# Feed-forward of a two-layer decoder trunk: first products as seven block products per pair of row tiles and token half, hidden rows through memory

## Chip, cores and metric

One core of a Trainium2 chip runs the whole inference step as one program. The metric is the device time of one execution in microseconds, from the first to the last instruction.

## What is computed

Each of the two layers ends with a SwiGLU feed-forward, behind the mixer's output projection and a layer norm. The part of the reference that matters:

```
D_MODEL = 1024                          # 8 row tiles of 128 (KT)
D_FF = -(-8 * D_MODEL // (3 * 256)) * 256   # 2816: 22 row tiles of 128 (FT)

def _post_block(x, mix, w1, w3, w2, g1, b1, g2, b2):
    x = _layer_norm(ALPHA * x + mix.astype(x.dtype), g1, b1)
    ff = (jax.nn.silu(x @ w1) * (x @ w3)) @ w2
    return _layer_norm(ALPHA * x + ff, g2, b2)
```

There are 1024 prompt and 32 sample tokens, so T is 1056 columns. Everything is held transposed: features on partitions, tokens along the columns.

## The kernel before

Every 32-bit operand of a large product is split into a rounded high part and the low remainder, and a product tile is three matmuls (high by high, high by low, low by high). The first products take one of the 22 hidden row tiles at a time, its w1 and w3 tile, over three token chunks of 352 columns and all eight row tiles of the input: 3 x 8 x 2 x 3 matmuls. ScalarE takes the silu of the one half, VectorE multiplies it by the other, and both split the result into the hidden row's high and low part, which stay on the chip. After two hidden tiles (a pair) their products with w2 for the pair before are run and added to the residual, so that first and second products alternate pair by pair, eleven pairs in all. The last pair is taken with the one before it in token parts of 384, 384 and 288, so that the closing layer norm can follow part by part. In the same stage, ahead of this, run the output projection and the first layer norm. Elsewhere in the program the first projection (tile names `pe_...`) already multiplies by blocks of 264 columns.

Of the kernel before, what the change touches and what calls it, by code (L numbers as in the profile page):

```python
# [22 lines left out]
P = 128  # L23
# [5 lines left out]
NCH = 3  # L29
# [734 lines left out]
def project_and_feed(nc, k, name, oT, w_out, row, w13, w2, out=None):  # L764
# [3 lines left out]
    PAIRS = FT // 2  # L768
    LAST = PAIRS - 1
    FIRST = [(0, 0), (0, 1), (1, 0), (1, 1), (0, 2), (1, 2)]  # L770
    with Stage(nc, name) as st:
        low = st.sb("x_low", [P, KT, T], F32R)
        with Stage(nc, name + "_aside0") as tmp:
            over_high = tmp.sb("s", [P, KT, T])
        high = st.sb("x_high", [P, KT, T], F32R)
        with Stage(nc, name + "_raw") as tmp:
            raw13 = tmp.sb("13", [P, 2, KT, P])
        late_high = st.sb("late_high", [P, 2, KT, P], F32R)
        PARTS = (384, 384, T - 768)
        sums, rstd = st.sb("sums", [P, PARTS[0]]), st.sb("rstd", [P, PARTS[0]])  # L780
        eps = st.sb("eps", [P, 1])
        first13 = st.sb("w13_first", [P, 2, 2, KT, P], F32R)
        with Stage(nc, name + "_aside") as tmp:
            aside13 = tmp.sb("s", [P, 4 * KT * P])
        second13 = st.sb("w13_second", [P, 2, 2, KT, P], F32R)
        W13 = first13, second13
        with Stage(nc, name + "_out") as tmp:
            wo = [tmp.sb(n, [P, KT, KT, P], F32R) for n in ("w_high", "w_low")]
        h = [st.sb("h_" + n, [P, 2, 2, T], F32R) for n in ("high", "low")]
        with Stage(nc, name + "_aside2") as tmp:  # L790
            aside2 = tmp.sb("s", [P, 4 * KT * P])
        W2 = [st.sb("w2_" + n, [P, 2, KT, P], F32R) for n in ("high", "low")]
        with Stage(nc, name + "_raw_") as tmp:
            raw2 = tmp.sb("2", [P, 2, KT, P])
        late_low = st.sb("late_low", [P, 2, KT, P], F32R)
        S, G = st.sb("silu", [P, 2, PARTS[0]]), st.sb("gated", [P, 2, PARTS[0]])
        up, down = st.ps("up", [P, 2, NCH, 512]), st.ps("down", [P, 2, 512])
        (wo_high, wo_split, xo_high, xo_split, o_product, o_added) = map(
            st.sem, ("wo_high", "wo_split", "xo_high", "xo_split", "o_product", "o_added"))
        (added_up, summed, mean_of, centred, squared, squares_up, var_of, root, inverse, scaled, done, stored) = map(  # L800
            st.sem, ("added_up", "summed", "mean_of", "centred", "squared", "squares_up", "var_of", "root", "inverse", "scaled",
                     "done", "stored"))
        (w13_loaded, w2_loaded, w13_high, w13_split, w2_high, w2_split, x_high, x_split, gate, value, activated, gated, h_high,
         h_split, product, added) = map(st.sem, ("w13_loaded", "w2_loaded", "w13_high", "w13_split", "w2_high", "w2_split",
                                                 "x_high", "x_split", "gate", "value", "activated", "gated", "h_high",
                                                 "h_split", "product", "added"))
        wo_loaded = st.slots("wo_loaded")
        cols = lambda c: slice(c * CH, (c + 1) * CH)
        part = lambda c: slice(sum(PARTS[:c]), sum(PARTS[:c + 1]))
        of = lambda j: cols(j) if j < NCH else part(j - NCH)  # L810
        size = lambda j: CH if j < NCH else PARTS[j - NCH]
        outs = KT * NCH
        n_w = KT * P
        aside = {1: aside2, 0: aside13}
        spare = lambda j: aside[1 if j == NCH - 1 else 0]

        def squares(j):
            return spare(j)[:, 0:KT * CH].rearrange("p (n t) -> p n t", n=KT) if j < NCH else oT[:, :, of(j)]

        def square_sums(j):  # L820
            return spare(j)[:, 3 * n_w:3 * n_w + CH] if j < NCH else over_high[:, 0, of(j)]

        X_high = lambda n, c: high[:, n, of(c)]
        X_low = lambda n, c: low[:, n, of(c)]
        x = lambda j: k.xT[:, :, of(j)]
        wide = lambda a, kts=KT: a[:, None, :].to_broadcast([P, kts, a.shape[-1]])

        def stats(j):

            bank = {0: 0, 1: 1, NCH: 1, NCH + 1: 0, NCH + 2: 1}  # L830
            w = size(j)
            return (down[:, 0, 0:w], down[:, 1, 0:w]) if j == NCH - 1 else (up[:, 0, bank[j], 0:w], up[:, 1, bank[j], 0:w])

        def middle(eng, step):

            step(eng, 1, 1)
            with eng.Fori(1, PAIRS // 2) as n:
                for v in range(2):
                    step(eng, 2 * n + v, v)

        with nc.Block() as block:
            @block.sync
            def _(sp):
                for m in range(KT):
                    if m >= 2:
                        sp.wait_ge(wo_split, m - 1)
                    sp.dma_start(raw13[:, m % 2], w_out[m]).then_inc(wo_loaded[m % 2], 16)

                def load13(f, wait=True):
                    if wait:  # L850
                        sp.wait_ge(w13_split, f)
                    sp.dma_start(raw13[:], w13[f]).then_inc(w13_loaded, 16)

                sp.wait_ge(wo_split, KT)
                load13(0, wait=False)
                load13(1)
                for v in range(2):
                    load13(2 + v)
                sp.wait_ge(o_product, outs)
                sp.dma_start(raw2[:], w2[0]).then_inc(w2_loaded, 16)  # L860

                def step(sp, i, slot):
                    for v in range(2):
                        load13(2 * i + 2 + v)
                    sp.wait_ge(w2_split, i)
                    sp.dma_start(raw2[:], w2[i]).then_inc(w2_loaded, 16)

                middle(sp, step)
                sp.wait_ge(w2_split, LAST)
                sp.dma_start(raw2[:], w2[LAST]).then_inc(w2_loaded, 16)  # L870
                if out is not None:
                    for c in range(NCH):
                        sp.wait_ge(done, (NCH + c + 1) * KT)
                        sp.dma_start(out[:, :, of(NCH + c)].rearrange("m p t -> p m t"), x(NCH + c)).then_inc(stored, 16)
                    sp.wait_ge(stored, 16 * NCH)

            @block.tensor
            def _(pe):
                def mean(j):
                    pe.wait_ge(summed, j + 1)  # L880
                    pe.matmul(stats(j)[0], k.mean_w[:], sums[:, 0:size(j)], start=True, stop=True).then_inc(mean_of, 1)

                def variance(j):
                    pe.wait_ge(squares_up, j + 1)
                    pe.matmul(stats(j)[1], k.mean_w[:], square_sums(j), start=True, stop=True).then_inc(var_of, 1)

                for c in range(NCH):
                    for m in range(KT):
                        n = c * KT + m
                        if c == 0:  # L890
                            pe.wait_ge(wo_split, m + 1)
                        if m == 0:
                            pe.wait_ge(xo_split, c + 1)
                        if n >= 2:
                            pe.wait_ge(o_added, n - 1)
                        multiply(pe, down[:, n % 2, 0:CH], lambda q: (wo[0][:, m, q], wo[1][:, m, q]),
                                 lambda q: (X_high(q, c), X_low(q, c)), KT).then_inc(o_product, 1)
                        if c and m == 1:
                            mean(c - 1)
                        if c and m == 4:  # L900
                            variance(c - 1)

                def half(f_slot, c, bank, h, sem):
                    multiply(pe, up[:, h, bank, 0:size(c)], lambda n: (W13[f_slot][:, 0, h, n], W13[f_slot][:, 1, h, n]),
                             lambda n: (X_high(n, c), X_low(n, c)), KT).then_inc(sem, 1)

                for s, (f, c) in enumerate(FIRST):
                    pe.wait_ge(w13_split, f + 1)
                    pe.wait_ge(x_split, c + 1)
                    if s >= NCH:  # L910
                        pe.wait_ge(h_split, s - NCH + 1)
                    half(f, c, s % NCH, 0, gate)
                    if s == 0:
                        pe.wait_ge(o_added, outs)
                        mean(NCH - 1)
                    half(f, c, s % NCH, 1, value)
                    if s == 1:
                        variance(NCH - 1)

                def make(f, u):  # L920
                    pe.wait_ge(w13_split, f + 1)
                    for c in range(NCH):
                        pe.wait_ge(h_split, f * NCH + c - NCH + 1)
# [2356 lines left out]
```

## Time and profile before

| | |
|---|---|
| time, median of 3 runs | 3281.7 us (3278.9 to 3282.09) |
| the profiled execution's own time / its span | 3278.6 us / 3276.0 us |
| TensorE matmuls | 2955.2 us busy (90%), 19939 instructions |
| TensorE weight loads | 2674.6 us busy (82%) |
| VectorE | 1791.1 us busy (55%) |
| ScalarE | 958.3 us busy (29%) |
| mean granted TensorE clock | 0.936 |
| six groups of the first products (`f_up`) | x1056 matmuls each, 340.3 to 347.7 us busy, mean 322 to 329 ns |
| loads of a w1 and w3 tile (`f_raw`, 1024 KB) | 44 issues, 4.8 us to landing |

Matmuls are pipelined: a row's mean duration overlaps the next one's, so the time that a matmul costs is the distance between two starts. "Releaser" is what ended an idle time. The two feed-forward stages carry tile names that begin with `f_`.

### The profile page before, as it was taken

How to read it: one execution, taken by the hardware profiler on the slowest of the kernel's cores; microseconds unless marked ns; L12 is line 12 of the kernel's file. 1: busy time of each engine (PE TensorE's matmuls, PEld its weight loads, DVE VectorE, ACT ScalarE, POOL GpSimd, SP SyncE). 2: the span in 40 equal slices, each digit the busy share in tenths (PEclk: the TensorE clock that was granted, in tenths of full speed). 3: DMA queues.
4: the chain of work that ended last, by engine and by line, in shares of the span. 5: the costliest groups of instructions: out<-in, count | busy, mean ns of one | idle time of the engine just before them, and what ended most of it. 6: DMA issues, size and time to landing. Idle time of an engine off the chain costs nothing. (4 is left out here: it accounts for less than half of the span.)

```text
span 3276.0 us, 50062 instructions
## 1 busy us (share of the span) xinstructions
PE 2955.2 (90%) x19939; PEld 2674.6 (82%) x19939; DVE 1791.1 (55%) x3359; ACT 958.3 (29%) x1778; POOL 321.9 (10%) x281
## 2 busy tenths in 40 slices
PE   8998899969899999999996975678799999999996
PEld 7997466638799999999995953645599999999995
DVE  7885388737465334444345339887364344433345
ACT  5554166632433000000003116646332000000003
POOL 0000100005000000000000624744000000000000
PEclk9999899975799999999998977889899999999998
DMA  5655210041211111111100412301211111111101
GB/s 205 201 180 183 67 40 2 1 152 41 87 35 50 65 39 39 38 51 38 64 14 13 125 62 64 112 27 38 69 38 65 39 39 40 52 39 40 65 14 53
DMA packets 81722, 211.82 MB, mean 65 GB/s; under 512 B 13128, under 2 KB 44008, under 8 KB 72676
## 3 DMA queue, kind: packets, MB, share of 16 engines
q1 hardware_dynamic: 78100, 196.39, 17.4%
q0 software_dynamic: 1936, 9.38, 1.1%
q8 instruction: 144, 2.36, 0.3%
q10 hardware_dynamic: 1488, 3.24, 0.3%
q14 instruction: 54, 0.44, 0.0%
HBM read 177.97 MB, written 35.36 MB: 65 GB/s over the span
## 5 line engine op out<-in xcount | busy, mean ns | idle before, releaser
L176 PE MATMUL f_up<-f_x_high,f_w_first 128*128 128x352 f32 (+2 forms) x1056 | 347.7, 329 | 13.8 <-issue 13.8
L178 PE MATMUL f_up<-f_x_high,f_w_first 128*128 128x352 f32 (+2 forms) x1056 | 344.7, 326 | 0.0
L176 PE MATMUL f_up<-f_x_high,f_w_second 128*128 128x352 f32 (+2 forms) x1056 | 344.4, 326 | 0.0
L178 PE MATMUL f_up<-f_x_high,f_w_second 128*128 128x352 f32 (+2 forms) x1056 | 342.6, 324 | 0.0
L177 PE MATMUL f_up<-f_x_low,f_w_first 128*128 128x352 f32 (+2 forms) x1056 | 342.3, 324 | 0.0
L177 PE MATMUL f_up<-f_x_low,f_w_second 128*128 128x352 f32 (+2 forms) x1056 | 340.3, 322 | 0.0
L1228 DVE TENSOR_TENSOR f_gated<-f_silu,f_up 128x352 f32<-128x352 f32 x108 | 56.3, 521 | 506.1 <-PE f_up L178 506.1
L176 PE MATMUL f_down<-f_h_high,f_w_high 128*128 128x352 f32 (+2 forms) x960 | 313.3, 326 | 15.5 <-issue 7.3
L177 PE MATMUL f_down<-f_h_low,f_w_high 128*128 128x352 f32 (+2 forms) x960 | 309.8, 323 | 0.0
L178 PE MATMUL f_down<-f_h_high,f_w_low 128*128 128x352 f32 (+2 forms) x960 | 309.6, 322 | 0.0
L1242 DVE TENSOR_TENSOR xT_sb<-xT_sb,f_down 128x352 f32<-128x352 f32 x384 | 198.6, 521 | 160.7 <-PE f_down L178 160.7
L1054 ACT ACTIVATE f_silu<-f_up 128x352 f32<-128x352 f32 x108 | 50.3, 465 | 681.5 <-PE f_up L178 681.5
L176 PEld LDWEIGHTS f_up<-f_x_high,f_w_first 128*128 128x128 f32 x1056 | 200.9, 190 | 15.9 <-issue 15.2
L176 PEld LDWEIGHTS f_down<-f_h_high,f_w_high 128*128 128x128 f32 x960 | 180.7, 188 | 25.4 <-issue 10.2
L177 PEld LDWEIGHTS f_up<-f_x_low,f_w_first 128*128 128x128 f32 x1056 | 200.2, 190 | 0.7
L176 PEld LDWEIGHTS f_up<-f_x_high,f_w_second 128*128 128x128 f32 x1056 | 199.6, 189 | 0.2
L178 PEld LDWEIGHTS f_up<-f_x_high,f_w_first 128*128 128x128 f32 x1056 | 199.4, 189 | 0.0
L177 PEld LDWEIGHTS f_up<-f_x_low,f_w_second 128*128 128x128 f32 x1056 | 198.9, 188 | 0.2
L178 PEld LDWEIGHTS f_up<-f_x_high,f_w_second 128*128 128x128 f32 x1056 | 197.9, 187 | 0.0
L1058 ACT ACTIVATE f_h_high<-f_gated 128x352 fp32r<-128x352 f32 x108 | 53.8, 498 | 442.3 <-DVE f_gated L1228 442.3
L178 PEld LDWEIGHTS f_down<-f_h_high,f_w_low 128*128 128x128 f32 x960 | 180.9, 188 | 0.0
L177 PEld LDWEIGHTS f_down<-f_h_low,f_w_high 128*128 128x128 f32 x960 | 180.9, 188 | 0.0
(540 smaller groups left out, 6576.0 us busy)
## 6 DMA issues: line engine op xcount, KB each, us to landing
f_raw<-w SPq DMA_DIRECT2D x44, 1024.0 KB, 4.8
pe_raw<-w_in_e SPq DMA_DIRECT2D x54, 512.0 KB, 4.4
f_raw__2<-w SPq DMA_DIRECT2D x22, 1024.0 KB
pe<-pe_y SPq DMA_DIRECT2D x54, 264.0 KB, 2.5
odd_oT<-w_in_o SPq DMA_DIRECT2D x18, 512.0 KB, 4.0
po<-po_y SPq DMA_DIRECT2D x8, 528.0 KB, 2.9
pages_kv<-cache_cmp SPq DMA_DIRECT2D x32, 128.0 KB, 3.4
pages_kv<-cache_slc SPq DMA_DIRECT2D x32, 128.0 KB, 2.1
```

The source lines that it names most:

```text
L176: pe.matmul(out, wh, xh, start=n == 0, stop=False)
L177: pe.matmul(out, wh, xl, start=False, stop=False)
L178: return pe.matmul(out, wl, xh, start=False, stop=n == depth - 1)
L1054: act.activation(S[:, n % 2, 0:CH], up[:, 0, c, 0:CH], ACT.Silu).then_inc(activated, 1)
L1058: act.activation(h[0][:, slot, n // NCH, cols(c)], G[:, n % 2, 0:CH], ACT.Copy).then_inc(h_high, 1)
L1228: dve.tensor_tensor(out=G[:, n % 2, 0:CH], in0=S[:, n % 2, 0:CH], in1=up[:, 1, c, 0:CH], op=ALU.mult).then_inc(gated, 1)
L1242: ins = dve.tensor_tensor(out=xm, in0=xm, in1=down[:, n % 2, 0:CH], op=ALU.add)
```

## The change

The first products of 18 of the 22 hidden tiles are done in seven block products instead of eight: the input's eight row tiles are two blocks of four (`KQ`), the tokens two halves of 528 columns, each of two quarters of 264 (`QUART`), and the w1 and w3 tiles are the two output rows. Sums and differences of weight blocks and of input blocks are made on VectorE, rounded and split like any operand, and the seven products are combined by ScalarE copies, VectorE adds and accumulation in PSUM. The first four tiles are done directly, in 264-column products, one half at the start and the other at the end (`plain`). The hidden row is stored to memory and read back in a second phase, which multiplies by w2 in groups of pairs (one, two, two, two pairs, then four pairs for each token part). The output projection goes over four quarters instead of three chunks, and so does the first layer norm. The unit loops are unrolled, where a hardware loop ran over the pairs before.

```
--- before.py
+++ after.py
...
-    PAIRS = FT // 2
-    LAST = PAIRS - 1
-    FIRST = [(0, 0), (0, 1), (1, 0), (1, 1), (0, 2), (1, 2)]
+    DIRECT, RING = 4, 5
+    A, B, C = range(3)
+    BANK = (A, C, A, B, A, C, A)
+    ORDER = (1, 0, 2, 3, 4, 5, 6)
+    QUARTERS = 4
+    visits = [*range(FT), *range(1, DIRECT), 0]
+    V = len(visits)
+    plain = lambda v: v < DIRECT or v == V - 1
+    halves_of = lambda v: (0,) if v < DIRECT else (0, 1) if v < FT else (1,)
+    units = [(v, half) for v in range(V) for half in halves_of(v)]
+    U = len(units)
+    units_of = lambda v: [u for u in range(U) if units[u][0] == v]
+    is_plain = lambda u: plain(units[u][0])
+    scheme = lambda u: sum(not is_plain(t) for t in range(u))
+    products = []
+    for v in range(V):
+        if plain(v):
+            products += [(u, r) for u in units_of(v) for r in range(8)]
+        else:
+            products += [(u, p) for p in ORDER for u in units_of(v)]
+    N = len(products)
+    weights = [(v, p) for v in range(V) for p in (range(4) if plain(v) else ORDER)]
...
+    pair_order = [*range(DIRECT // 2, FT // 2), *range(DIRECT // 2)]
+    GROUPS = ((0,), (1, 2), (3, 4), (5, 6))
+    PARTS = (384, 384, T - 768)
+    outs = KT * NCH
+    B_BANK = (6, 7, 4, 5)
+    passes = [(0, (7, 8)), (0, (9, 10)), (1, (7, 8, 9, 10)), (2, (7, 8, 9, 10))]
...
+    hidden = nc.dram_tensor(name + "_hidden", [FT, P, T], F32, kind="Internal").ap()
...
+        def x_source(x):
+            if x >= B12:
+                return block(x - B12, 0, 1)
+            half, p = divmod(x, PRODUCTS)
+            return {0: block(half, 0, 0), 3: block(half, 1, 0), 5: block(half, 1, 1)}.get(p, x_sum_of(x))
+        def weight_source(v, p):
+            r = raws[v % 2]
+            if plain(v):
+                return r[:, p // 2, p % 2 * KQ:(p % 2 + 1) * KQ]
+            return (r[:, 0, 0:KQ], sums[:, 0], sums[:, 1], r[:, 0, KQ:KT], r[:, 1, 0:KQ], sums[:, 1], r[:, 1, KQ:KT])[p]
...
+                def store(u):
+                    v, half = units[u]
+                    sp.wait_ge(gated, gate_at[u, 1])
+                    sp.dma_start(hidden[visits[v]][:, half * HALF:(half + 1) * HALF], G[:, u % 2]).then_inc(h_stored[u % 2], 16)
+                def load2(i):
+                    if i == 0:
+                        sp.wait_ge(product, first_free)
+                    elif i == 1:
+                        sp.wait_ge(product, N)
+                    else:
+                        sp.wait_ge(w2_split, 2 * (i - 1))
+                    sp.dma_start(raw2[i % 2][:], w2[pair_order[i]]).then_inc(w2_loaded[i % 2], 16)
+                def load_hidden(i, u):
+                    for parity in range(2):
+                        sp.wait_ge(h_stored[parity], 16 * ((u - parity) // 2 + 1))
+                    if i:
+                        sp.wait_ge(h_split, 2 * i)
+                    f = 2 * pair_order[i]
+                    sp.dma_start(h_raw[:], hidden[f:f + 2].rearrange("f p t -> p f t")).then_inc(h_loaded, 16)
...
+                for n, (u, p) in enumerate(products):
+                    v, s = units[u][0], u % 2
+                    g, xo = weight_of(u, p), operand_of(u, p)
+                    pe.wait_ge(w_split, g + 1)
+                    pe.wait_ge(x_split, rank[xo] + 1)
+                    if is_plain(u):
+                        begins, ends = p % 2 == 0, p % 2 == 1
+                        bank = 3 * s + p // 2 % 3
+                        if p == 0 and u >= 2:
+                            pe.wait_ge(gated, gate_at[u - 2, 1])
+                        if p == 0 and u == 1:
+                            pe.wait_ge(o_added, QUARTERS * KT)
+                        if p == 6:
+                            pe.wait_ge(activated, silu_at[u, 0])
+                    else:
+                        begins, ends = p in (0, 1, 3), True
+                        bank, t = 3 * s + BANK[p], scheme(u)
+                        if begins and is_plain(u - 2):
+                            pe.wait_ge(gated, gate_at[u - 2, 1])
+                        elif p == 0:
+                            pe.wait_ge(gated, gate_at[u - 2, 0])
+                        elif p == 1:
+                            pe.wait_ge(sum_two, t - 1)
+                        elif p == 3:
+                            pe.wait_ge(sum_one, t - 1)
+                        if p == 2:
+                            pe.wait_ge(one_up, t + 1)
+                        elif p == 4:
+                            pe.wait_ge(two_up, t + 1)
+                        elif p == 5:
+                            pe.wait_ge(five_up, t + 1)
+                        elif p == 6:
+                            pe.wait_ge(sum_five, t + 1)
+                    to = acc[:, bank, 0:QUART]
+                    for t in range(KQ):
+                        wh, wl = W[:, g % RING, 0, t], W[:, g % RING, 1, t]
+                        xh, xl = x_high_of(xo)[:, t], x_low_of(xo)[:, t]
+                        pe.matmul(to, wh, xh, start=begins and t == 0, stop=False, skip_group_check=True)
+                        pe.matmul(to, wh, xl, start=False, stop=False, skip_group_check=True)
+                        mm = pe.matmul(to, wl, xh, start=False, stop=ends and t == KQ - 1, skip_group_check=True)
+                    mm.then_inc(product, 1)
...
+                def second(n, m, columns, where, pairs):
+                    if n == 2:
+                        pe.wait_ge(gated, gate_at[U - 1, 1])
+                    if n >= 4:
+                        pe.wait_ge(added, n - 3)
+                    multiply(pe, acc[:, B_BANK[n % 4], 0:columns],
+                             lambda t: (W2[slot(pairs[t // 2])][:, 0, t % 2, m], W2[slot(pairs[t // 2])][:, 1, t % 2, m]),
+                             lambda t: (H[slot(pairs[t // 2])][:, 0, t % 2, where], H[slot(pairs[t // 2])][:, 1, t % 2, where]),
+                             2 * len(pairs)).then_inc(down, 1)
+                for a, pairs in enumerate(GROUPS):
+                    pe.wait_ge(w2_split, 2 * (pairs[-1] + 1))
+                    pe.wait_ge(h_split, 2 * (pairs[-1] + 1))
+                    for i in range(outs):
+                        m, c = divmod(i, NCH)
+                        second(a * outs + i, m, CH, cols(c), pairs)
...
+                for n in range(N + 1):
+                    if n:
+                        u, p = products[n - 1]
+                        t, s, to = scheme(u), u % 2, acc[:, 3 * (u % 2):3 * (u % 2) + 3, 0:QUART]
+                        if not is_plain(u) and p in (0, 1, 2):
+                            act.wait_ge(product, n)
+                            if p == 1:
+                                act.wait_ge(gated, gate_at[u - 2, 1])
+                                act.activation(Y[:, s, 1, QUART:HALF], to[:, C], ACT.Copy).then_inc(five_up, 1)
+                            elif p == 0:
+                                act.activation(kept[:, s, 0], to[:, A], ACT.Copy).then_inc(one_up, 1)
+                            else:
+                                act.activation(kept[:, s, 1], to[:, A], ACT.Copy).then_inc(two_up, 1)
+                    if n in silu_of:
+                        u, q = silu_of[n]
+                        s = u % 2
+                        if is_plain(u):
+                            act.wait_ge(product, n)
+                            if q == 0 and u >= 2:
+                                act.wait_ge(gated, gate_at[u - 2, 1])
+                            act.activation(kept[:, s, q], acc[:, 3 * s + 2 * q, 0:QUART], ACT.Silu).then_inc(activated, 1)
+                        else:
+                            act.wait_ge(sum_two if q else sum_one, scheme(u) + 1)
+                            y = Y[:, s, 0, q * QUART:(q + 1) * QUART]
+                            act.activation(y, y, ACT.Silu).then_inc(activated, 1)
...
+                def sum_w(g):
+                    if g >= len(weights) or plain(weights[g][0]) or weights[g][1] not in (1, 2, 4, 5):
+                        return
+                    v, p = weights[g]
+                    r = raws[v % 2]
+                    if p == 1:
+                        dve.wait_ge(w_loaded[v % 2], 16 * (v // 2 + 1))
+                        out_, a, b, op = sums[:, 0], r[:, 1, 0:KQ], r[:, 1, KQ:KT], ALU.add
+                    elif p == 2:
+                        out_, a, b, op = sums[:, 1], sums[:, 0], r[:, 0, 0:KQ], ALU.subtract
+                    elif p == 4:
+                        out_, a, b, op = r[:, 1, 0:KQ], r[:, 0, 0:KQ], r[:, 1, 0:KQ], ALU.subtract
+                    else:
+                        out_, a, b, op = sums[:, 1], r[:, 0, KQ:KT], sums[:, 1], ALU.subtract
...
+                    dve.tensor_tensor(out=out_, in0=a, in1=b, op=op).then_inc(w_summed, 1)
+                def sum_x(x):
...
+                    if p == 1:
+                        a, b, op = block(half, 0, 1), block(half, 0, 0), ALU.subtract
+                    elif p == 4:
+                        a, b, op = block(half, 1, 1), block(half, 0, 1), ALU.subtract
+                    elif p == 2:
+                        a, b, op = x_sum_of(half * PRODUCTS + 4), block(half, 0, 0), ALU.add
+                    else:
+                        a, b, op = block(half, 1, 0), x_sum_of(half * PRODUCTS + 2), ALU.subtract
+                    dve.tensor_tensor(out=x_sum_of(x), in0=a, in1=b, op=op).then_inc(x_summed, 1)
...
+                for n in range(N + 2):
+                    if 0 < n <= N:
+                        u, p = products[n - 1]
+                        t, s, to = scheme(u), u % 2, acc[:, 3 * (u % 2):3 * (u % 2) + 3, 0:QUART]
+                        if not is_plain(u) and p in (3, 4, 5):
+                            dve.wait_ge(product, n)
+                            if p == 3:
+                                dve.wait_ge(one_up, t + 1)
+                                dve.tensor_tensor(out=Y[:, s, 0, 0:QUART], in0=kept[:, s, 0], in1=to[:, B], op=ALU.add).then_inc(sum_one, 1)
+                            elif p == 4:
+                                dve.wait_ge(five_up, t + 1)
+                                y = Y[:, s, 1, QUART:HALF]
+                                dve.tensor_tensor(out=y, in0=y, in1=to[:, A], op=ALU.add).then_inc(sum_five, 1)
+                            else:
+                                dve.wait_ge(two_up, t + 1)
+                                dve.tensor_tensor(out=Y[:, s, 0, QUART:HALF], in0=kept[:, s, 1], in1=to[:, C], op=ALU.add).then_inc(sum_two, 1)
+                    for u, q in gate_of.get(n, ()):
+                        s = u % 2
+                        to = G[:, s, q * QUART:(q + 1) * QUART]
+                        dve.wait_ge(activated, silu_at[u, q])
+                        if q == 0 and u >= 2:
+                            dve.wait_ge(h_stored[s], 16 * (u // 2))
+                        if is_plain(u):
+                            dve.wait_ge(product, n)
+                            dve.tensor_tensor(out=to, in0=kept[:, s, q], in1=acc[:, 3 * s + (0 if q else 1), 0:QUART], op=ALU.mult).then_inc(gated, 1)
+                        elif q == 0:
+                            dve.wait_ge(product, n)
+                            dve.tensor_tensor(out=to, in0=Y[:, s, 0, 0:QUART], in1=acc[:, 3 * s + A, 0:QUART], op=ALU.mult).then_inc(gated, 1)
                         else:
+                            dve.wait_ge(sum_five, scheme(u) + 1)
+                            dve.tensor_tensor(out=to, in0=Y[:, s, 0, QUART:HALF], in1=Y[:, s, 1, QUART:HALF], op=ALU.mult).then_inc(gated, 1)
+                    for g in due(n):
+                        sum_w(g + 2)
+                        rest_w(g)
...
```

## Rows read from the trace of the kernel before

**Rows 1.** Windows: stretch, length; busy PE, PEld, DVE, ACT, POOL; clock; DMA share; GB/s.
```profile
20.00:220.00 200.00, 191.08 (x1554) 190.35 (x1553) 168.25 (x275) 112.24 (x216) 3.91 (x8) 0.98 0.55 183
...
983.00:1700.00 717.00, 709.58 (x4340) 705.54 (x4339) 305.55 (x418) 75.84 (x139) 0.00 (x0) 1.00 0.12 45
```
**Rows 2.** Timeline of TensorE: two starts twenty matmuls apart, in either shape.
```profile
99.83 0.28 PE L563 MATMUL pe_acc<-pe_x_more,pe_w_high 128*128 128x264 f32 x1
...
102.24 0.28 PE L565 MATMUL pe_acc<-pe_x_more,pe_w_low 128*128 128x264 f32 x1
...
1199.76 0.32 PE L177 MATMUL f_up<-f_x_low,f_w_first 128*128 128x352 f32 x1
...
1203.00 0.32 PE L176 MATMUL f_up<-f_x_high,f_w_second 128*128 128x352 f32 x1
```
**Rows 3.** Tile views of `f_out_w_high` and `pe_acc`: duration ns min/median/max.
```profile
L1086 DVE TENSOR_TENSOR f_out_w_low<-f_raw,f_out_w_high x16: 1216/1219/1226, 883.8 to 2372.5; 128x1024 fp32r<-128x1024 f32 x16
...
L579 ACT ACTIVATE pe_one<-pe_acc x28: 372/391/392, 15.3 to 297.0; 128x264 f32<-128x264 f32 x28
...
L665 DVE TENSOR_TENSOR pe_y<-pe_y,pe_acc x26: 420/422/428, 35.1 to 292.7; 128x264 f32<-128x264 f32 x26
```

More of the change, by code:

```diff
@@ new lines, in project_and_feed @@
+    scheme = lambda u: sum(not is_plain(t) for t in range(u))
[7 more added lines that the diff above has]
+    weights = [(v, p) for v in range(V) for p in (range(4) if plain(v) else ORDER)]
+    weight_at = {vp: n for n, vp in enumerate(weights)}
+    last_weight = lambda v: weight_at[v, 3 if plain(v) else 6]
@@ new lines, in weight_of, with operand_of @@
+    def weight_of(u, p):
+        v = units[u][0]
+        return weight_at[v, (p // 2 % 2) * 2 + p % 2] if plain(v) else weight_at[v, p]
+    B12 = 2 * PRODUCTS
+    def operand_of(u, p):
+        half = units[u][1]
+        if is_plain(u):
+            quarter, rows = p // 4, p % 2
+            return B12 + half if quarter and not rows else half * PRODUCTS + (5 if quarter else 3 if rows else 0)
+        return half * PRODUCTS + p
+    freed = [max(n + 1 for n, (u, p) in enumerate(products) if weight_of(u, p) == g) for g in range(len(weights))]
@@ new lines, in project_and_feed @@
+    x_freed = {x: max(n + 1 for n, (u, p) in enumerate(products) if operand_of(u, p) == x) for x in range(B12 + 2)}
+    first_free = max(x_freed[x] for x in (*range(PRODUCTS), B12))
+    x_order = [0, 3, 5, B12, 1, 4, 2, 6, 8, 7, 9, 10, 11, 13, 12, B12 + 1]
+    rank = {x: n for n, x in enumerate(x_order)}
+    x_sum_count = {1: 1, 4: 2, 2: 3, 6: 4, 8: 5, 11: 6, 9: 7, 13: 8}
+    silu_of, gate_of = {}, {}
+    for n, (u, p) in enumerate(products):
+        if is_plain(u):
+            if p in (1, 5):
+                silu_of[n + 1] = (u, p // 4)
+            if p in (3, 7):
+                gate_of.setdefault(n + 1, []).append((u, p // 4))
+        else:
+            if p in (4, 6):
+                silu_of[n + 1] = (u, p // 2 - 2)
+            if p == 6:
+                gate_of.setdefault(n + 1, []).insert(0, (u, 0))
+                gate_of.setdefault(n + 2, []).append((u, 1))
@@ new lines, in project_and_feed @@
+    silu_at = {uq: n + 1 for n, uq in enumerate(silu_of[at] for at in sorted(silu_of))}
+    gate_at = {uq: n + 1 for n, uq in enumerate(uq for at in sorted(gate_of) for uq in gate_of[at])}
+    w_sum_count = lambda v, p: 4 * sum(not plain(t) for t in range(v)) + {1: 1, 2: 2, 4: 3, 5: 4}[p]
+    due = lambda n: [g for g in range(4, len(weights)) if (freed[g - RING] if g >= RING else 0) == n]
+    TAIL = first_free
+    X_SUM = ((5, 1), (6, 4), (8, 2), (9, 6), (17, 8), (19, 11), (21, 9), (22, 13))
@@ L803, in project_and_feed @@
[L803 to L807, printed above, removed]
+                     "done", "y_stored"))
@@ L834, in middle, with x_high_of, x_low_of @@
[L834 to L842, printed above, removed]
+        o_cols = lambda q: quarter(q % 2)
+        LAST_LN = QUARTERS + NCH - 1
+        def x_high_of(x):
+            return late[:, 0] if x > B12 else X[1][:, 5, 0] if x == B12 else X[x // PRODUCTS][:, x % PRODUCTS, 0]
+        def x_low_of(x):
+            return late[:, 1] if x > B12 else X[1][:, 5, 1] if x == B12 else X[x // PRODUCTS][:, x % PRODUCTS, 1]
@@ L843, in _, with x_place_free @@
+        def x_place_free(eng, x):
+            if x < PRODUCTS:
+                eng.wait_ge(xo_split, QUARTERS)
+                eng.wait_ge(o_product, 2 * KT)
+            else:
+                eng.wait_ge(o_product, QUARTERS * KT)
+            if x == 12:
+                eng.wait_ge(product, x_freed[B12])
+            if x > B12:
+                eng.wait_ge(product, first_free)
+        slot = lambda i: i % 4
+        with nc.Block() as block_:
+            @block_.sync
             def _(sp):
@@ L859, in _ @@
[L859 to L870, printed above, removed]
+                    sp.dma_start(wo_raw[:, m % 2], w_out[m]).then_inc(wo_loaded[m % 2], 16)
@@ new lines, in _ @@
+                load13(0)
+                load13(1)
+                for v in range(V):
+                    if v + 2 < V:
+                        load13(v + 2)
+                    if v == FT:
+                        load2(0)
+                        load_hidden(0, units_of(v - 1)[-1])
+                    for u in units_of(v):
+                        store(u)
+                load_hidden(1, units_of(FT - 1)[-1])
+                load2(1)
+                for i in range(2, len(pair_order)):
+                    load2(i)
+                    load_hidden(i, U - 1)
@@ L880, in mean @@
                     pe.wait_ge(summed, j + 1)
-                    pe.matmul(stats(j)[0], k.mean_w[:], sums[:, 0:size(j)], start=True, stop=True).then_inc(mean_of, 1)
+                    pe.matmul(mean_bank(j), k.mean_w[:], statistic(j), start=True, stop=True).then_inc(mean_of, 1)
                 def variance(j):
                     pe.wait_ge(squares_up, j + 1)
-                    pe.matmul(stats(j)[1], k.mean_w[:], square_sums(j), start=True, stop=True).then_inc(var_of, 1)
-                for c in range(NCH):
+                    pe.matmul(var_bank(j), k.mean_w[:], statistic(j), start=True, stop=True).then_inc(var_of, 1)
@@ new lines, in _ @@
+                for n, (u, p) in enumerate(products):
+                    v, s = units[u][0], u % 2
[9 more added lines that the diff above has]
+                            pe.wait_ge(o_added, QUARTERS * KT)
+                        if p == 6:
+                            pe.wait_ge(activated, silu_at[u, 0])
[26 more added lines that the diff above has]
+                    mm.then_inc(product, 1)
+                    if n == 3:
+                        mean(QUARTERS - 1)
+                    if n == 9:
+                        variance(QUARTERS - 1)
@@ new lines, in _ @@
+                for a, pairs in enumerate(GROUPS):
[4 more added lines that the diff above has]
+                        second(a * outs + i, m, CH, cols(c), pairs)
+                for t, (c, pairs) in enumerate(passes):
+                    pe.wait_ge(w2_split, 2 * (pairs[-1] + 1))
+                    pe.wait_ge(h_split, 2 * (pairs[-1] + 1))
+                    for m in range(KT):
+                        second(pass_at(t) + m, m, PARTS[c], part(c), pairs)
@@ L898, in _ @@
                         if c and m == 1:
[L899 removed]
+                            mean(QUARTERS + c - 1)
                         if c and m == 4:
[L901 to L918, printed above, removed]
@@ L937, in step @@
-                def step(pe, i, slot):
-                    make(2 * i, 0)
-                    make(2 * i + 1, 1)
-                    use(i - 1, 1 - slot, first=isinstance(i, int) and i == 1)
-                middle(pe, step)
-                def weights(f, m):
-                    if f < 2:
-                        return W2[0][:, f, m], W2[1][:, f, m]
-                    return late_high[:, f - 2, m], late_low[:, f - 2, m]
-                def hidden(f, c):
-                    slot = (LAST - 1 + f // 2) % 2
-                    return h[0][:, slot, f % 2, part(c)], h[1][:, slot, f % 2, part(c)]
@@ new lines, in affine, with round_w @@
+                        act.activation(xk, xk, ACT.Identity, bias=k.lnp[:, ln, 1, kt:kt + 1],
+                                       scale=k.lnp[:, ln, 0, kt:kt + 1]).then_inc(done, 1)
+                def round_w(g):
+                    v, p = weights[g]
+                    if g < RING:
+                        act.wait_ge(o_product, 3 * KT + g // 2 + 1)
+                    if not plain(v) and p in (1, 2, 4, 5):
+                        act.wait_ge(w_summed, w_sum_count(v, p))
+                    else:
+                        act.wait_ge(w_loaded[v % 2], 16 * (v // 2 + 1))
+                    if g >= RING:
+                        act.wait_ge(product, freed[g - RING])
+                    act.activation(W[:, g % RING, 0], weight_source(v, p), ACT.Copy).then_inc(w_high, 1)
@@ new lines, in round_x, with place_free @@
+                def round_x(x):
+                    if x < B12 and x in x_sum_count:
+                        act.wait_ge(x_summed, max(x_sum_count[x], {4: 3, 11: 7, 2: 4, 9: 8}.get(x, 0)))
+                    else:
+                        half = x - B12 if x >= B12 else x // PRODUCTS
+                        act.wait_ge(done, (2 * half + 2) * KT)
+                        x_place_free(act, x)
+                    act.activation(x_high_of(x), x_source(x), ACT.Copy).then_inc(x_high, 1)
+                def place_free(i):
+                    if i == 0:
+                        act.wait_ge(product, first_free)
+                    elif i < 4:
+                        act.wait_ge(product, N)
+                    else:
+                        act.wait_ge(down, outs * (1 + (i - 4 + 1) // 2))
@@ L1012, in _ @@
-                out_high(1)
+                for m in range(4):
+                    out_high(m)
                 split_out(1)
-                out_high(2)
+                out_high(4)
+                out_high(5)
                 split_out(2)
-                for m in range(3, KT):
-                    out_high(m)
-                square(0)
-                first_high(0)
-                deviation(0)
-                affine(0)
-                split_in(0)
-                square(1)
-                act.wait_ge(squares_up, 2)
@@ L1060, in _ @@
-                middle(act, step)
-                for c in range(NCH):
-                    for f in range(2):
-                        s = 2 * NCH * LAST + 2 * c + f
-                        silu(s, s % NCH, PARTS[c])
-                        if c and f == 0:
-                            square(NCH + c - 1)
-                        if c == 0 and f == 0:
-                            act.wait_ge(product, (LAST - 1) * outs)
-                        hidden_high(s, f, NCH + c)
-                    if c:
-                        deviation(NCH + c - 1)
-                        affine(NCH + c - 1)
@@ L1073, in _ @@
-                square(2 * NCH - 1)
-                deviation(2 * NCH - 1)
-                affine(2 * NCH - 1)
-            @block.vector
+                out_high(6)
+                out_high(7)
+                split_out(3)
+                for q in range(2):
+                    square(q)
+                    deviation(q)
+                    affine(q)
+                round_x(0)
+                round_x(3)
+                square(2)
+                round_w(0)
+                round_w(1)
@@ L1078, in _, with out_low @@
+                for i in range(1, len(pair_order)):
+                    for a in range(2):
+                        high_h(i, a)
+                    for a in range(2):
+                        high_w2(i, a)
+                for j in range(QUARTERS, LAST_LN + 1):
+                    square(j)
+                    deviation(j)
+                    affine(j)
+            @block_.vector
             def _(dve):
-                def out_low(c):
-                    dve.wait_ge(xo_high, c + 1)
-                    dve.tensor_tensor(out=low[:, :, cols(c)], in0=oT[:, :, cols(c)], in1=high[:, :, cols(c)].bitcast(F32),
+                def out_low(q):
+                    dve.wait_ge(xo_high, q + 1)
+                    high = o_high[q // 2][:, :, o_cols(q)]
+                    dve.tensor_tensor(out=o_low[q // 2][:, :, o_cols(q)], in0=oT[:, :, quarter(q)], in1=high.bitcast(F32),
@@ L1233, in add @@
-                def add(i, first=False):
-                    for n in range(outs):
-                        m, c = divmod(n, NCH)
-                        dve.wait_ge(product, i * outs + n + 1)
-                        xm = k.xT[:, m, cols(c)]
-                        if first:
-                            ins = dve.scalar_tensor_tensor(out=xm, in0=xm, scalar=ALPHA, in1=down[:, n % 2, 0:CH],
-                                                           op0=ALU.mult, op1=ALU.add)
-                        else:
-                            ins = dve.tensor_tensor(out=xm, in0=xm, in1=down[:, n % 2, 0:CH], op=ALU.add)
-                        ins.then_inc(added, 1)
@@ L1245, in step @@
-                def step(dve, i, slot):
-                    steady(i, slot, 0)
-                    split13(2 * i + 2, 0, (2 * i + 1) * NCH)
-                    steady(i, slot, 1)
-                    add(i - 1, first=isinstance(i, int) and i == 1)
-                    split13(2 * i + 3, 1, (2 * i + 2) * NCH)
-                    split2(i)
-                middle(dve, step)
-                def add_last(c, ms):
-                    for m in ms:
-                        n = c * KT + m
-                        dve.wait_ge(product, (LAST - 1) * outs + n + 1)
-                        xm = k.xT[:, m, part(c)]
-                        dve.tensor_tensor(out=xm, in0=xm, in1=down[:, n % 2, 0:PARTS[c]], op=ALU.add).then_inc(added, 1)
@@ L1281, in _ @@
-                centre(2 * NCH - 1)
-                sum_squares(2 * NCH - 1)
-                invert(2 * NCH - 1)
-                dve.wait_ge(inverse, 2 * NCH + 1)
+                for m in range(3):
+                    out_weight_low(m)
+                add_out(0)
+                out_weight_low(3)
+                add_out(1)
+                out_low(1)
+                out_weight_low(4)
+                add_out(2)
+                out_weight_low(5)
+                add_out(3)
+                out_low(2)
@@ new lines, in _ @@
+                out_weight_low(6)
+                add_out(4)
+                out_weight_low(7)
+                add_out(5, 6)
+                out_low(3)
+                add_out(7)
+                for q in range(1, QUARTERS):
+                    n = q * KT
+                    sum_up(q - 1)
+                    add_out(n, n + 1)
+                    centre(q - 1)
+                    add_out(n + 2)
+                    if q == 3:
+                        rest_x(0)
+                    add_out(n + 3)
+                    sum_squares(q - 1)
+                    add_out(n + 4)
+                    if q == 3:
+                        rest_x(3)
+                        rest_w(0)
+                    add_out(n + 5)
+                    if q == 3:
+                        rest_w(1)
+                        rest_x(5)
+                    invert(q - 1)
+                    scale(q - 1)
+                    add_out(n + 6)
+                    if q == 3:
+                        rest_w(2)
+                        rest_w(3)
+                    add_out(n + 7)
@@ new lines, in add @@
+                def add(n, m, columns, where, first=False):
+                    dve.wait_ge(down, n + 1)
+                    xm, from_ = k.xT[:, m, where], acc[:, B_BANK[n % 4], 0:columns]
+                    if first:
+                        ins = dve.scalar_tensor_tensor(out=xm, in0=xm, scalar=ALPHA, in1=from_, op0=ALU.mult, op1=ALU.add)
+                    else:
+                        ins = dve.tensor_tensor(out=xm, in0=xm, in1=from_, op=ALU.add)
+                    ins.then_inc(added, 1)
@@ new lines, in _ @@
+                for a in range(len(GROUPS)):
+                    for i in range(outs):
+                        m, c = divmod(i, NCH)
+                        add(a * outs + i, m, CH, cols(c), first=a == 0)
+                        if i in (1, 3):
+                            low_h(2 * a + 1, i // 2)
+                        if i in (6, 8):
+                            low_w2(2 * a + 1, i // 2 - 3)
+                        if i in (12, 14):
+                            low_h(2 * a + 2, i // 2 - 6)
+                        if i in (17, 19):
+                            low_w2(2 * a + 2, i // 2 - 8)
@@ new lines, in _ @@
+                for m in range(KT):
+                    add(pass_at(0) + m, m, PARTS[0], part(0))
+                    if m % 4 < 2:
+                        low_h(9 + m // 4, m % 2)
+                    else:
+                        low_w2(9 + m // 4, m % 2)
+                for m in range(KT):
+                    add(pass_at(1) + m, m, PARTS[0], part(0))
+                for c in range(1, NCH):
+                    j, n = QUARTERS + c - 1, pass_at(c + 1)
+                    sum_up(j)
+                    for m in range(2):
+                        add(n + m, m, PARTS[c], part(c))
+                    centre(j)
+                    add(n + 2, 2, PARTS[c], part(c))
+                    add(n + 3, 3, PARTS[c], part(c))
+                    sum_squares(j)
+                    add(n + 4, 4, PARTS[c], part(c))
+                    invert(j)
+                    scale(j)
+                    for m in range(5, KT):
+                        add(n + m, m, PARTS[c], part(c))
```

467 lines of the change are left out of this document (197 added, 270 removed).

## The prediction

> Where the change acts, TensorE bounds the kernel: in the 717 us in which one layer's feed-forward makes and uses its hidden rows TensorE is busy 709.6 us, at full granted clock [rows 1]. Only fewer or shorter matmuls move the end there.
>
> First products now: 6336 matmuls of 352 columns, both layers together. After: per layer 18 visits x 2 halves x 7 products x 12 matmuls, plus 8 direct units x 96, so 7584 in all, of 264 columns, 10.2% fewer columns. One issues every 0.162 us at 352 columns (3.24 us for twenty), and the first projection, which already runs 264-column products, issues one every 0.1205 us (2.41 us for twenty) [rows 2]. So 1026 us become 914 us: 112 us less, all on the path. The narrower matmul has no visible fixed cost. Second products keep their columns; the output projection does too, in quarters.
>
> What comes back: the combining adds, copies and weight sums go to VectorE and ScalarE, which have room: in the 264-column stage VectorE is busy 168 of 200 us and TensorE still 191 [rows 1], and its pieces are short (391 ns copies, 422 ns sums) against 1.45 us for a product (twelve times 0.1205) [rows 3]. At the start of each layer VectorE makes operand sums and remainders, 21 pieces of 1056 columns at about 1.25 us (from 1219 ns for 1024 [rows 3]), 26 us within some 49 us of products, beside weights, normalization and gating; I allow 7 us of waits a layer. Storing and reading back the hidden rows, 12 MB each way and layer, is spread out; entering the second phase, with three pairs to split, may cost 3 us a layer. Short waits inside the 72 scheme units may add another 4 us in all. Sum: -112 + 14 + 6 + 4 = -88, 3194 us.
>
> The strongest way to the other side: every one of the 504 scheme products waits 0.25 us on a copy, sum or weight split because two in-order engines answer each other, which takes 126 us and gives about 3300 us.
>
> I predict 3194 us, range 3170 to 3228; faster 0.93, within 0.2% 0.02, slower 0.05.

## The result and the profile after

The changed kernel takes 3161.9 us (median of four, 3159.96 to 3162.84) against 3281.9 us (3278.9 to 3284.65): ratio 0.9634, 95% interval 0.9617 to 0.965, 120 us faster. The time lies below the forecast range of 3170 to 3228 us.

The page after: engines' busy time, share of the span and instructions. PE is TensorE and PEld its weight loads, DVE VectorE, ACT ScalarE, POOL GpSimd, SPq the queue that SyncE issues to; L1079 is line 1079 of the kernel.
```profile
span 3160.4 us, 54502 instructions
...
PE 2837.5 (90%) x21507; PEld 2564.7 (81%) x21507; DVE 1936.1 (61%) x3821; ACT 1270.6 (40%) x2386; POOL 321.8 (10%) x281
```
The windows after, to hold against [rows 1]: the untouched first projection, the first layer's first products, now a phase of their own, and the steady scheme inside that phase.
```profile
20.00:220.00 200.00, 191.03 (x1555) 190.30 (x1555) 168.53 (x276) 112.54 (x217) 3.90 (x8) 0.98 0.55 183
982.00:1453.65 471.65, 461.45 (x3762) 459.03 (x3761) 277.38 (x490) 199.30 (x406) 0.00 (x0) 0.99 0.24 84
1060.00:1400.00 340.00, 340.00 (x2810) 340.00 (x2809) 180.66 (x350) 128.88 (x286) 0.00 (x0) 1.00 0.23 81
```
TensorE is nearly as full as in the mixed stage before (97.8% of the phase against 99.0%), and without any idle time from 1060 to 1400 us; ScalarE's share is 42% where it was 11%, VectorE's 59% where it was 43%. The timeline after, two starts twenty matmuls apart, to hold against [rows 2]: 2.42 us, 0.121 each.
```profile
1299.77 0.28 PE L1079 MATMUL f_acc<-f_x,f_w 128*128 128x264 f32 x1
...
1302.19 0.28 PE L1078 MATMUL f_acc<-f_x,f_w 128*128 128x264 f32 x1
```
The tile views after of `f_x` in the first layer and of `f_x_late` in both (count; durations; first and last start) give the number of matmuls: 1244 + 8 on each of three lines, 3756 a layer.
```profile
L1077 PE MATMUL f_acc<-f_x,f_w x1244: 279/282/795, 982.0 to 1453.3; 128*128 128x264 f32 x178
...
L1077 PE MATMUL f_acc<-f_x_late,f_w x16: 279/282/286, 1447.8 to 2864.4; 128*128 128x264 f32 x16
```
A copy in the scheme costs what the one in [rows 3] did (tile view of `f_acc`):
```profile
L1213 ACT ACTIVATE f_y<-f_acc x78: 370/391/395, 1039.6 to 2844.8; 128x264 f32<-128x264 f32 x78
```
The account below adds up the distances from each TensorE start to the next in the two feed-forward stages of the traces, each put to the later matmul. "Over" is what distances of more than 1.3 times the median hold beyond the usual distance: idle time and half-clock stretches. All in us, both layers. The time of the first products less its "over", divided by their number, gives the usual distance: 0.1620 us before and 0.1211 after.

| kernel | first products (matmuls) | of it over | second products | of it over | norm's matmuls | output projection | sum |
|---|---|---|---|---|---|---|---|
| before | 1048.2 (6336) | 21.5 | 533.8 | 27.4 | 40.0 | 192.4 | 1814.4 |
| after | 934.7 (7512) | 24.7 | 526.3 | 20.7 | 46.0 | 191.9 | 1698.9 |
| eighth product given back | 1047.8 (8448) | 24.7 | 527.8 | 22.3 | 46.0 | 192.5 | 1814.1 |
| before, loop unrolled | 1039.2 (6336) | 12.8 | 532.3 | 26.1 | 40.0 | 192.6 | 1804.1 |
| early read | 933.5 (7512) | 23.5 | 514.0 | 8.4 | 45.7 | 192.8 | 1686.0 |

The sum falls by 115.5 us, the profiled span by 115.6: nothing outside the feed-forward took part in these two executions. The medians lie 120 us apart; the executions of the kernel before spread over more than that difference of 4 us.

TensorE's longer waits in the second layer's feed-forward (us in total, times, longest). Before, beside those at the loop rounds, which stand with the second experiment: the closing parts (issue, L1259), and the add of a product to the residual (L1242), shortly behind eight of the changes to second products.
```profile
PE f_down L176 <- issue: 3.6, 3, 1.9
PE f_down L176 <- DVE xT_sb L1242: 2.3, 8, 0.3
PE f_down L176 <- DVE xT_sb L1259: 1.4, 2, 0.8
```
After, they are gone and others have come: the entry into the second phase (L1481), the layer norms (L1022) and the start of the scheme (L1445), a weight split in the second phase (L1371), the scheme's end (L1215).
```profile
PE f_acc L176 <- DVE xT_sb L1481: 4.7, 1, 4.7
PE f_acc L1022 <- DVE f_stat L1284: 4.3, 2, 3.7
PE f_acc L1077 <- DVE f_gated L1445: 2.7, 1, 2.7
PE f_acc L176 <- DVE f_w L1371: 1.8, 1, 1.8
PE f_acc L1077 <- ACT f_kept L1215: 1.5, 2, 0.9
```

### The profile page after: what moved, and what is told of

It is laid out like the page before. It is cut to its first block and busy times, and to the rows that moved or that the text cites. A ratio compares the mean times of both kernels' runs of the same rounds, so it can differ in the third digit from the quotient of the medians.

```text
span 3160.4 us, 54502 instructions
## 1 busy us (share of the span) xinstructions
PE 2837.5 (90%) x21507; PEld 2564.7 (81%) x21507; DVE 1936.1 (61%) x3821; ACT 1270.6 (40%) x2386; POOL 321.8 (10%) x281
## 5 line engine op out<-in xcount | busy, mean ns | idle before, releaser
L1077 PE MATMUL f_acc<-f_x,f_w 128*128 128x264 f32 x2488 | 708.6, 285 | 12.2 <-DVE f_gated L1445 5.4
L1079 PE MATMUL f_acc<-f_x,f_w 128*128 128x264 f32 x2488 | 709.5, 285 | 0.0
L1078 PE MATMUL f_acc<-f_x,f_w 128*128 128x264 f32 x2488 | 705.5, 284 | 0.0
L1077 PEld LDWEIGHTS f_acc<-f_x,f_w 128*128 128x128 f32 x2488 | 470.8, 189 | 16.2 <-issue 8.9
L1078 PEld LDWEIGHTS f_acc<-f_x,f_w 128*128 128x128 f32 x2488 | 470.8, 189 | 0.2
L1079 PEld LDWEIGHTS f_acc<-f_x,f_w 128*128 128x128 f32 x2488 | 469.6, 189 | 0.0
L176 PE MATMUL f_acc<-f_h,f_w 128*128 128x352 f32 (+2 forms) x1056 | 346.7, 328 | 11.5 <-DVE xT_sb L1481 8.0
L177 PE MATMUL f_acc<-f_h,f_w 128*128 128x352 f32 (+2 forms) x1056 | 342.0, 324 | 0.0
L178 PE MATMUL f_acc<-f_h,f_w 128*128 128x352 f32 (+2 forms) x1056 | 341.3, 323 | 0.0
L1483 DVE TENSOR_TENSOR xT_sb<-xT_sb,f_acc 128x352 f32<-128x352 f32 (+2 forms) x208 | 108.7, 523 | 221.5 <-PE f_acc L178 221.4
L1151 ACT ACTIVATE f_w<-f_raw 128x512 fp32r<-128x512 f32 x208 | 129.5, 628 | 227.8 <-PE f_acc L1079 225.4
L1319 DVE TENSOR_TENSOR f_w<-f_raw,f_w 128x512 fp32r<-128x512 f32 x208 | 142.9, 688 | 112.6 <-ACT f_w L1151 112.2
L176 PEld LDWEIGHTS f_acc<-f_h,f_w 128*128 128x128 f32 x1056 | 200.1, 190 | 13.8 <-DVE xT_sb L1481 8.5
L177 PEld LDWEIGHTS f_acc<-f_h,f_w 128*128 128x128 f32 x1056 | 200.4, 190 | 1.1
L178 PEld LDWEIGHTS f_acc<-f_h,f_w 128*128 128x128 f32 x1056 | 200.1, 189 | 0.0
L176 PE MATMUL f_acc<-f_o_high,f_out_w 128*128 128x264 f32 x512 | 149.6, 292 | 20.6 <-DVE f_out_w L1269 20.1
L178 PE MATMUL f_acc<-f_o_high,f_out_w 128*128 128x264 f32 x512 | 147.0, 287 | 0.0
L177 PE MATMUL f_acc<-f_o_low,f_out_w 128*128 128x264 f32 x512 | 146.3, 286 | 0.0
L563 PE MATMUL pe_acc<-pe_x_more,pe_w_high 128*128 128x264 f32 x380 | 110.3, 290 | 18.6 <-DVE pe_x_more L480 9.8
L176 PEld LDWEIGHTS f_acc<-f_o_high,f_out_w 128*128 128x128 f32 x512 | 97.8, 191 | 21.8 <-DVE f_out_w L1269 21.3
```

What stands on the lines that cost most here:

```text
L176: pe.matmul(out, wh, xh, start=n == 0, stop=False)
L177: pe.matmul(out, wh, xl, start=False, stop=False)
L178: return pe.matmul(out, wl, xh, start=False, stop=n == depth - 1)
L563: pe.matmul(to, wh, xh, start=begins and q == 0, stop=False, skip_group_check=True)
L1077: pe.matmul(to, wh, xh, start=begins and t == 0, stop=False, skip_group_check=True)
L1078: pe.matmul(to, wh, xl, start=False, stop=False, skip_group_check=True)
```

## Experiments

**An eighth product.** Is it the columns, or the two-phase order around them?

```
+ if not is_plain(u) and p == 6:
+     aside = acc[:, 6 + s, 0:QUART]
+     ...   # the twelve matmuls of this product, into aside
```


> The changed kernel, with an eighth block product given back to each of the 78 scheme units: a repeat of the seventh, into a PSUM bank that nothing reads, so the output is unchanged. First products then have the columns of the kernel before (8448 matmuls of 264). Theory (the gain is the columns that TensorE no longer issues, new waits and old waits cancel): 78 x 12 x 0.121 us = 113 us more than the changed kernel, 3275 us, within 0.5% of the kernel before. Rival (the two-phase order, without alternation and hardware loop, carries a good part of the gain, and TensorE waits inside the scheme): the added products partly fill waits, and the time stays below 3255 us, at least 25 us under the kernel before.

Measured: 3272.2 us, ratio to the kernel before 0.9975 (0.9962 to 0.9988), 110 us over the changed kernel. With the old number of columns the old time is back, and the first products take 1047.8 us against 1048.2. Their "over" stays at the 24.7 us of the changed kernel, so the added products filled no wait. The rival's 25 us are not there; 4 to 12 us in the interval may be the rest of the change, though the traced stages differ by 0.3 us alone.

**The kernel before, its loop unrolled.**

```
-    step(eng, 1, 1)
-    with eng.Fori(1, PAIRS // 2) as n:
-        for v in range(2):
-            step(eng, 2 * n + v, v)
+    for i in range(1, LAST):
+        step(eng, i, i % 2)
```


> The kernel before, with the hardware loop over the pairs of the feed-forward unrolled, all else as it was. Theory (the kernel before had losses of its own, which the change removed beside the columns and which I did not credit): the idle times of 2.6 to 3.1 us that end with issue at the loop's rounds in the second layer, and the half-clock stretch behind one of them, go; 10 to 17 us less than the kernel before, about 3268 us. Rival (those gaps are not the loop's, or come back elsewhere): within 4 us of the kernel before.

Measured: 3262.7 us, ratio 0.9947 (0.9932 to 0.9962). The timeline of the kernel before at a loop round in the second layer:
```profile
2857.14 0.32 PE L178 MATMUL f_down<-f_h_high,f_w_low 128*128 128x352 f32 x1
2860.20 0.42 PE L176 MATMUL f_up<-f_x_high,f_w_first 128*128 128x352 f32 x1 [2.74 <-issue]
```
TensorE's waits in the second layer's products (us in total, times, longest), before:
```profile
PE f_up L176 <- issue: 10.9, 4, 2.9
```
and unrolled:
```profile
PE f_up L176 <- issue: 2.9, 1, 2.9
```
Three of the four go, with the half clock behind one: the second layer's first products take 520.3 us in place of 529.1. The fourth stands ahead of the first round and stays. In the first layer the rounds show no such gap in either kernel. The account falls by 10.3 us and the profiled span by 13.7, of the 17 that the ratio gives; the rest isn't located.

With the loop unrolled in both, the two orders can be held against each other at the old number of columns: the changed kernel with its eighth product takes 3272.2 us, the kernel before, unrolled, 3262.7, and the accounts differ by 10.0 us. The two-phase order by itself costs about 10 us; what the unrolling gives back is of that size.

The Trainium skill ("Runtime: NRT & Kernel Launch", Instruction fetch mechanics) says that a taken branch to code outside the fetched pages waits for its fetch. The three idle times of 2.4 to 2.8 us at the rounds agree, as they go with the branch; that a fetch fills them is not shown, and why the first layer has none, no run here shows.

**A quarter less of each scheme product.**

```
- for t in range(KQ):
+ last_t = KQ - 1 if is_plain(u) else KQ - 2
+ for t in range(last_t + 1):
      ...   # the last matmul's stop flag goes by last_t too
```


> The changed kernel, with the last of the four row tiles left out of every scheme product, so part of the computation is missing; copies, sums, splits and transfers are unchanged. Theory (TensorE's issue bounds the scheme, VectorE and ScalarE have room): 1638 matmuls fewer at 0.121 us, 198 us less, about 2964 us. Rival (the two in-order engines and the waits between them are already close to the bound): less than 150 us come off, the time stays over 3010 us, and the trace shows TensorE waiting on weight splits, copies or gated rows in most scheme units.

Measured, in a single run: 2962.5 us, 199 less than the changed kernel. The window of this kernel inside the scheme, columns as above:
```profile
1060.00:1300.00 240.00, 240.00 (x1990) 240.00 (x1989) 169.40 (x331) 121.21 (x268) 0.00 (x0) 1.00 0.29 105
```
TensorE has no idle time in it, with VectorE at 71%. Towards both ends of the scheme some waits grow: "over" in the first products is 29.7 us, against 24.7 in the changed kernel. The rival, two in-order engines near the bound, falls.

**The second pair read back ahead of the last store.**

```
+ if v == V - 1:
+     load_hidden(1, units_of(FT - 1)[-1])
  for u in units_of(v):
      store(u)
- load_hidden(1, units_of(FT - 1)[-1])     # stood behind the loop over v
```


> The changed kernel, with one transfer moved: the second pair's hidden rows are read back ahead of the last hidden row's store on the queue, not behind it. Theory (entering the second phase waits on this read behind the store, as VectorE's program stops 4.8 and 6.3 us for its split and its adds hold TensorE): the gaps of 3.5 and 5.1 us shortly after the second phase begins go, and the half-clock stretches behind them, 8 to 14 us less than the changed kernel, about 3151 us. Rival (another wait, the weights' split or the second read, ends there next): less than 3 us of change.

Measured: 3146.1 us, ratio to the kernel before 0.9584 (0.9564 to 0.9604), 16 us under the changed kernel by the medians, 10.0 by the profiled spans. The changed kernel's timeline behind the start of the second layer's second phase, TensorE:
```profile
2871.84 0.32 PE L178 MATMUL f_acc<-f_h,f_w 128*128 128x352 f32 x1
2876.90 0.66 PE L176 MATMUL f_acc<-f_h,f_w 128*128 128x352 f32 x1 [4.74 <-DVE xT_sb L1481]
```
the queue and ScalarE in the same stretch:
```profile
2845.17 22.14 SPq L974 DMA_DIRECT2D f_hidden<-f_gated  x3
2867.43 0.37 SPq L991 DMA_DIRECT2D f_h_raw<-f_hidden  x1
...
2874.04 2.06 ACT L1174 ACTIVATE f_h<-f_h_raw 128x1056 fp32r<-128x1056 f32 x2 [10.09 <-DMA f_h_raw<-f_hidden]
```
and VectorE:
```profile
2868.38 0.52 DVE L1481 SCALAR_TENSOR_TENSOR xT_sb<-xT_sb,f_acc 128x352 f32<-128x352 f32 x1 [0.43 <-PE f_acc L178]
2875.16 1.26 DVE L1366 TENSOR_TENSOR f_h<-f_h_raw,f_h 128x1056 fp32r<-128x1056 f32 x1 [6.26 <-ACT f_h L1174]
2876.33 0.95 DVE L1481 SCALAR_TENSOR_TENSOR xT_sb<-xT_sb,f_acc 128x352 f32<-128x352 f32 x2
```
The waits name the add (L1481), but the add stood behind the split (L1366), the split behind ScalarE's rounding, that behind the read, and the read behind the stores on its queue (L974), the last of which waited for the last gated row. Behind the gap TensorE ran at 1.2 GHz for a while (window, busy TensorE, clock, DMA share, GB/s):
```profile
2877.00:2882.50 5.50, 5.50 (x19) 0.50 0.55 178
```
With the read ahead the queue has it before the last store:
```profile
2855.63 0.37 SPq L991 DMA_DIRECT2D f_h_raw<-f_hidden  x1
...
2865.85 0.32 SPq L974 DMA_DIRECT2D f_hidden<-f_gated  x1
```
and ScalarE rounds as soon as the last first products are done:
```profile
2865.38 2.06 ACT L1175 ACTIVATE f_h<-f_h_raw 128x1056 fp32r<-128x1056 f32 x2 [2.58 <-PE f_acc L1080]
```
Both gaps (3.5 us in the first layer, 5.1 in the second) are gone, and the second products take 514.0 us in place of 526.3.

## Why the prediction was right in kind and too small in size

The direction and the cause were right: the kernel became 120 us faster, 3281.9 to 3161.9 us, because TensorE, which bounds the feed-forward, has fewer columns to issue. In steady flow a matmul of 352 columns costs 0.1620 us and one of 264 costs 0.1211: 6336 x 0.1620 less 7512 x 0.1211 is 117 us. Shown from both sides: with an eighth product per unit given back, in a bank that nothing reads, the time was 3272.2 us, 0.25% from the kernel before; with a quarter of each scheme product left out it fell by 199 us, where 1638 matmuls at 0.1211 us are 198.

Below, "waits" is what the distances between TensorE's matmul starts hold beyond the usual distance, idle time and half-clock stretches together, in the feed-forward stages of both layers.

- **Count of matmuls, mis-sized.** The prediction took 7584, as the description of the change does: four tiles direct in both token halves. In the second half only one is; `visits` sends the other three through the scheme, so there are 39 scheme units a layer and not 36. The trace counts 7512. The 72 fewer are 8.7 us.
- **Price of a 264-column matmul, right.** Taken as 0.1205 us from the first projection, measured 0.1211; no fixed cost shows in the narrower shape. The 0.0006 us over 7512 matmuls take 4.5 us back.
- **The sum of what comes back, the step that failed.** It charged 24 us of new waits (14 at the start of the layers, 6 for the second phase, 4 in the scheme) and credited nothing for the waits that the old order held. New waits did come, and more than 24 us: 24.7 us in the first products, 20.7 in the second, and 6 us more for the norm's matmuls. But the kernel before had 21.5 and 27.4 of the same kind, from hardware loop rounds, changes between first and second products, and the closing parts, and most of those went. All that is not columns comes to about 1 us, not 24: the two errors nearly cancel, which nothing in the prediction foresaw.
- **What is shown of the old waits.** Unrolling the hardware loop alone in the kernel before took 10.3 us out of its feed-forward, 8.8 of them in the second layer's first products, and gave 3262.7 us (ratio 0.9947). Against that kernel the change gains 101 us, not 120. At equal columns and with no loop in either, the two-phase order costs about 10 us (3272.2 against 3262.7). The other old waits are told by the traces alone; no run removed them one by one.
- **Cost of entering the second phase, too low.** 3 us a layer were allowed. Reading the second pair's hidden rows ahead of the last store, not behind it, took 12.3 us out of the second products of both layers and gave 3146.1 us, ratio 0.9584 to the kernel before.
- **The strongest way to the other side did not come.** It was a wait of 0.25 us in each scheme product. In the steady scheme TensorE showed none, and it showed none with products a quarter shorter, with VectorE busy 71% of the time.

Of the 32 us between 3194 and 3162 the waits give 23, and the count less the price 4. The other 4 to 5 are the difference between the medians, 120 us apart, and the two traced executions, 115.6 apart; they have no place in the traces.

## What to carry to other kernels

Where TensorE issues without a break, price a change by matmul starts, count x distance, and count them by running the schedule's lists through to the last case. Charge new waits against the old waits that the change removes, not against zero; the old ones are found by listing the distances between matmul starts that stand out, loop rounds among them. Where a phase begins with data read back, look at what stands ahead of that read on its queue.

## What the runs showed of the hardware

The cost of a matmul here goes by its columns: 0.1620 us for 352 and 0.1211 us for 264, a ratio of 0.748 against 0.75. The Trainium skill ("TensorE: Matmul & The Clock Gate", Back-to-back issue gap) gives N/2.4 + 2.5 ns for an isolated matmul, 149 and 113 ns as an estimate by its figures, and says that this over-counts at large N. These pairs of loads and products in 32-bit operands run 8 to 9% above it; the measurement decides.

A pause of TensorE can cost more than its own length. In the changed kernel, where the second layer goes over to its second products, 5.1 us lay between two starts; behind them the granted clock was 0.50, the 1.2 GHz level, and matmuls of 352 columns started 0.293 us apart in place of 0.160 until 2882.3 us. A pause of 2.1 us later in the second phase brought such a stretch in the second layer and none in the first.
